# Expert loads in another slot order, and layer 0's state matmuls moved later in the program order

**Trace summary.** How to read it: one execution, slowest core, us unless ns; L and a number is a source line. 1 busy time by engine, 2 the same in 40 slices (tenths; PEclk the granted TensorE clock), 3 DMA queues, 4 the chain that set the end, 5 groups by cost and what they waited for, 6 DMA issues and landing times.

```text
span 1715.6 us, 25534 instructions
## 1 busy us (share of the span) xinstructions
PE 1662.2 (97%) x9976; PEld 1376.2 (80%) x9976; DVE 1173.9 (68%) x1512; ACT 914.6 (53%) x1190; POOL 146.0 (9%) x180
## 2 busy tenths in 40 slices
PE   9999789999999899999999999999999999999999
PEld 7766677999998677999866787878878787878787
DVE  5653721677667454444546889888797979888897
ACT  3352521543327243434333768777676868677774
POOL 1104000000000013322022200000000000000111
PEclk9999889999999999999889999999999999999999
DMA  8932703554423320000044989899897979899893
GB/s 343 375 135 82 280 29 110 224 189 166 147 88 110 132 104 1 2 2 2 2 178 181 407 363 398 358 380 405 328 422 310 430 307 428 352 379 370 366 423 139
DMA packets 41096, 405.02 MB, mean 236 GB/s; under 512 B 4784, under 2 KB 5072, under 8 KB 11664
## 3 DMA queue, kind: packets, MB, share of 16 engines
q1 hardware_dynamic: 34336, 372.64, 53.9%
q0 software_dynamic: 6672, 31.14, 4.5%
HBM read 379.49 MB, written 26.30 MB: 237 GB/s over the span
## 4 chain that ended last, share of the span: by engine, by line
PE 90%; DVE 6%; ACT 2%; issue 1%; POOL 0%; DVEq 0%; ACTq 0%; POOLq 0%
PE ps L2314 86%; DVE rest_ring L2121 1%; PE ps L3079 1%; PE ps L2774 1%; PE ps L2722 1%; DVE arena L1665 0%; DVE arena L1539 0%; PE ps L2516 0%; ACT arena L1248 0%; DVE arena L1678 0%; ACT arena L1261 0%; PE ps L3032 0%; DVE arena L1561 0%; DVE arena L1544 0%; POOL ring L922 0%
## 5 line engine op out<-in xcount | busy, mean ns | idle before, releaser
L2314 PE MATMUL ps<-head,hsel 128*128 128x512 f32 x1408 | 457.9, 396 | 2.7 <-DVE rest_ring L2121 2.7
L2314 PEld LDWEIGHTS ps<-head,hsel 128*128 128x128 f32 x1408 | 264.3, 188 | 61.5 <-DVE rest_ring L2121 7.7
L2121 DVE TENSOR_TENSOR rest_ring<-ring,head 128x2048 fp32r<-128x2048 f32 x128 | 291.0, 2284 | 13.6 <-ACT head L1400 13.6
L2314 PE MATMUL ps<-arena,ring 128*128 128x288 f32 (+9 forms) x1408 | 261.8, 351 | 6.0 <-DVE arena L2064 1.7
L1400 ACT ACTIVATE head<-ring 128x2048 fp32r<-128x2048 f32 x128 | 243.1, 1913 | 19.2 <-DMA ring<-in_moe_w 19.1
L2314 PEld LDWEIGHTS ps<-arena,ring 128*128 128x128 f32 (+4 forms) x1408 | 202.4, 190 | 59.5 <-issue 7.4
L2314 PE MATMUL ps<-rest_ring,hsel 128*128 128x512 f32 x512 | 199.7, 390 | 0.0
L2314 PE MATMUL ps<-head,actT_split 128*128 128x512 f32 x512 | 169.2, 394 | 6.5 <-issue 5.6
L2314 PE MATMUL ps<-rest_arena,head 128*128 128x288 f32 x704 | 174.7, 296 | 0.0
L2314 PE MATMUL ps<-rest_arena,rest_ring 128*128 128x288 f32 x528 | 155.5, 294 | 0.0
L2314 PE MATMUL ps<-h,ring 128*128 128x288 f32 (+2 forms) x624 | 133.5, 370 | 1.8 <-DVE h L1510 1.8
(11 more groups left out here) (387 smaller groups left out, 2481.6 us busy)
## 6 DMA issues: line engine op xcount, KB each, us to landing
ring<-in_moe_w SPq DMA_DIRECT2D x64, 2048.0 KB, 12.2
ring<-in_moe_w SPq DMA_DIRECT2D x64, 1024.0 KB, 7.9
arena<-in_moe_w SPq DMA_DIRECT2D x24, 2048.0 KB, 11.2
arena<-in_moe_w SPq DMA_DIRECT2D x24, 1024.0 KB, 6.6
ring<-in_ffn_w SPq DMA_DIRECT2D x11, 2048.0 KB, 7.6
ring<-in_ffn_w SPq DMA_DIRECT2D x11, 1024.0 KB, 5.0
moe_rows<-arena POOLq DMA_DIRECT2D x1, 6656.0 KB, 34.0
ring<-in_w_in SPq DMA_DIRECT2D x2, 3072.0 KB, 12.9
```

What stands on the lines that cost most here:

```text
L2121: V.tensor_tensor(mrest[s][:, o:o + w], mslot[s][:, o:o + w], mhead[c % 2][:, o:o + w].bitcast(F32), ALU.subtract).then_inc(sem("gu_split" ...
L2314: return nc.tensor.matmul(o, l, r, start=start, stop=stop, skip_group_check=skip)
```

**Timings so far.**

| what | before |
|---|---|
| median of 3 runs | 1718.44 us (1717.28 to 1719.15) |
| the profiled execution | 1717.28 us, span 1715.6 us |
| PE / PEld busy | 1662.2 us (97%) / 1376.2 us (80%) |
| DVE / ACT / GpSimd busy | 1173.9 / 914.6 / 146.0 us |
| DMA moved | 405.02 MB, mean 236 GB/s |
| the chain that ended last | PE 90%, DVE 6%, ACT 2% |

**Reference program.**

```python
h = _rms(x, W['norm_mix'][layer])
if layer % 2 == 0:
    out, s1, c1, k1, v1 = _ssd_swa_mixer(h, ssm[ie], conv[ie], ...)
    x = x + out
    x = x + _swiglu(_rms(x, W['norm_ffn'][layer]), ffn_gate, ffn_up, ffn_down)
else:
    out, S1, sh1 = _rwkv7_mixer(h, wkv[io], shift[io], ...)
    x = x + out
    x = x + _moe(_rms(x, W['norm_ffn'][layer]), router, moe_gate, moe_up, moe_down)
# _moe: logits = h @ router; top 2 of 8; gates = softmax(top 2)
#       y = sum over experts e of combine[..., e] * (silu(h @ wg[e]) * (h @ wu[e])) @ wd[e]
```

**Patch.** It has these parts:

- The four chunk slots are used in another order: chunks 0, 1, 2 go to ring slots 2, 1, 0 and chunk 3 to the arena (before: arena, 2, 1, 0). So chunk 0 waits for `WR3`, chunk 1 for `WR7` and the last state add, chunk 2 for the store of the wkv state, chunk 3 for the token norm `N4`; each is one gate later than before.
- The head split of chunk 0 moves on ACT from behind `WR2` to behind `WR6`, its rest split on DVE from between `WR2` and `WR5` to behind the token selection. The split of chunk 1 moves behind the first tokens' own split on both engines.
- The squares for the last norm go to another buffer.
- In layer 0, `QN 0` comes ahead of `Q 4`, `R 1` behind it, and `FS 4`, `FS 8`, `FS 12` each move to a later place in the list. The store of the first half of the SSM state is issued by GpSimd ahead of the second half's decays.

```diff
-        mslot = [ar[:, 0:SLOT], slot(2), slot(1), slot(0)]
-        mrest = [rest_arena[:, :]] + [rest_ring[:, i * SLOT:(i + 1) * SLOT] for i in (2, 1, 0)]
+        mslot = [slot(2), slot(1), slot(0), ar[:, 0:SLOT]]
+        mrest = [rest_ring[:, i * SLOT:(i + 1) * SLOT] for i in (2, 1, 0)] + [rest_arena[:, :]]
@@ the list of layer 0
         l0("Q", 3)
+        l0("QN", 0)
+        l0("Q", 4)
         l0("R", 1)
-        l0("QN", 0)
         l0("FS", 0)
-        l0("Q", 4)
-        l0("FS", 4)
         l0("Q", 5)
         l0("YS")
-        l0("FS", 8)
+        l0("FS", 4)
         l0("S", 0)
...
         l0("YQ")
-        l0("FS", 12)
+        l0("FS", 8)
         l0("O", 0)
...
         l0("PT", 1)
         l0("YR")
+        l0("FS", 12)
         l0("O", 1)
@@ the queue that issues the loads
-            sp.wait_ge(sem("yg_ready"), 5)
+            emptied(sp, base["WR3"])
             slot_freed()
             load_part(0, 0, 0, "gu")
             load_part(0, 0, 0, "dn")
-            emptied(sp, base["WR3"])
+            emptied(sp, base["WR7"])
+            emptied(sp, base["sS15"])
             slot_freed()
             load_part(0, 0, 1, "gu")
             load_part(0, 0, 1, "dn")
-            emptied(sp, base["WR7"])
-            emptied(sp, base["sS15"])
+            sp.wait_ge(sem("s_wkv_out"), 16)
             slot_freed()
             load_part(0, 0, 2, "gu")
             load_part(0, 0, 2, "dn")
-            sp.wait_ge(sem("s_wkv_out"), 16)
+            emptied(sp, base["N4"])
             slot_freed()
             load_part(0, 0, 3, "gu")
             load_part(0, 0, 3, "dn")
@@ GpSimd
-            for g in range(2):
                 pool.wait_ge(sem("sssm_ready"), DB * (g + 1))
                 pool.dma_start(out["s_ssm"][g], W(f"ssm{g}")).then_inc(sem(f"ssm{g}_out"), 16)
@@ ACT
-                A(aT[:, k, :], x[:, k, :], ACT.Square).then_inc(sem("sq_ready"), 1)
-                if k == 2:
+                A(xi[0][:, k, :], x[:, k, :], ACT.Square).then_inc(sem("sq_ready"), 1)
+                if k == KT - 2:
                     heads(0, 0, "gu", range(4))
...
                 if first:
-                    heads(j, 1, "gu", range(2))
                     for u in range(2):
                         token_heads(j, u)
                 else:
                     heads(j, 0, "gu", range(4))
                     rows_out(j)
-                    heads(j, 1, "gu", range(2))
+                heads(j, 1, "gu", range(2))
@@ DVE (sum_squares and PE's norm matmuls read xi[0] in place of aT)
-                if 1 < m < 6:
-                    rests(0, 0, "gu", range(m - 2, m - 1))
...
-            rests(0, 1, "gu", range(2))
+            rests(0, 0, "gu", range(4))
             for u in range(2):
                 token_rests(0, u)
+            rests(0, 1, "gu", range(2))
```

More of the change, by code:

```diff
@@ L2142, in _ @@
                 if 1 < m < KT - 1:
-                    sum_squares(aT, 32, m - 1)
-                if 1 < m < 6:
-                    rests(0, 0, "gu", range(m - 2, m - 1))
+                    sum_squares(xi[0], 32, m - 1)
                 if m == KT - 2:
-                    sum_squares(aT, 32, m)
-            sum_squares(aT, 32, KT - 1)
+                    sum_squares(xi[0], 32, m)
+            sum_squares(xi[0], 32, KT - 1)
             g = base["RL"]
@@ L2980, in _ @@
             pe.wait_ge(sem("sq_summed"), 3)
-            squares = aT.rearrange("p k t -> p (k t)")
             for c in range(3):
-                ins = mm(bank(g)[:, c:c + 1], squares[:, c * P:(c + 1) * P], C("ones")[:, 0:1], c == 0, c == 2, skip=True)
+                ins = mm(bank(g)[:, c:c + 1], xi2[:, c * P:(c + 1) * P], C("ones")[:, 0:1], c == 0, c == 2, skip=True)
             done(ins, g)
```

**Estimate beforehand.** PE was taken to set the end nearly everywhere, busy 97% of the span and 90% of the chain. 1718.4 + 4.4 (experts) + 2 (layer 0), less a little absorbed, gave 1723.5 us, between 1717 and 1729 us.

**Effect.** Run time went up by 0.82%.

The changed kernel takes 1732.7 us in the median (1729.2 to 1736.0), the kernel before 1718.5 us: a ratio of 1.0082, with a 95% interval of 1.0069 to 1.0095. It is 14 us slower, beyond the forecast's range.

What follows compares the result with a forecast made beforehand.

Steps and rivals of the forecast that it cites:

- PE's wait for the third chunk of weights (chunk 2): Start of the experts: chunk 2's first piece ready near 957.3 us, PE there at 952.9 us; costs 4.4 us.
- Splitting chunk 0 later should be free: Start of the experts: the later split of chunk 0 costs nothing, as PE gathers tokens meanwhile.
- The loads catch up afterwards: Experts: later chunk loads make up the delay, because the queue mostly waits for slots that PE frees; no cost.
- Layer 0, the adds behind the norm: Layer 0: last four DVE adds delay awaited scores by 3.6 us, less about 1.5 us given back; plus 2 us.
- Both signs: Layer 0: a gain of about 1.5 us where PE is full, and a slip of 3.6 us by four adds.
- The first store's earlier issue ends no wait: Layer 0: issuing the store of the state's first half earlier ends no wait; no time was counted for it.
- Less a little that may be absorbed: Whole kernel: a small unsized deduction from 1718.4 + 4.4 + 2, giving 1723.5 us.
- The strongest way to the other side: Layer 0 and experts: earlier queries close most PE waits, 184 to 212 us, chunk 2 lands sooner; 1714 us; faster by over 0.2%: 0.15.
- The other half: Start of the experts: chunk 2's load lands some us sooner, part of the way to 1714 us.

Runs made afterwards that it cites:

- third kernel: Layer 0's new list alone against the kernel before, GpSimd's second decays waiting for the first half's adds, first store behind them: 1721.8 us, ratio 1.0028.

**Why the prediction was wrong: the direction held, and three costs were put at nothing.**

The direction (slower) and the two places, the start of the experts and layer 0's mixer, were right. The forecast was 5 us of loss and the measurement 14 us, a ratio of 1.0082 (1.0069 to 1.0095). The main cause is that PE comes to wait for work that now stands later in another engine's order, or in a full stretch of the DMA engines, and then runs at half the clock for a while. In the traces layer 0 loses 8.1 us and the start of the experts 9.2 us. With only the expert stage's part of the change the kernel took 1726.8 us (9.3 us lost), with only layer 0's part 1723.4 us (5.7 us lost). Three steps failed: the forecast had nothing for the half clock behind a wait, nothing for chunk 1's later split on DVE, and nothing for GpSimd's later multiplications.

- **PE's wait for the third chunk of weights (chunk 2).** The prediction counted 4.4 us: a request when the state's store has landed, about 8 us for the load, one ACT piece and half of a DVE pair, against the time at which PE gets there. The trace shows 4.46 us, but that the number fits so well is luck. Set back by the 7.8 us that the changed kernel is late at the token selection, the request came as forecast (953.15 us less 7.8 is 945.3). The first rest was ready 1.4 us later than forecast, since the load took about 9 us, and PE got there 1.4 us later too: it had first waited 0.93 us for an activation, which the prediction had not. And the wait was only half of the stage's 9.2 us.
- **What a wait of PE leaves behind.** This failed step was put at nothing. After the 4.46 us the granted clock was 0.50 for some 6 us, the lower of the two levels, 1.2 GHz, and chunk 2's 24 matmuls took 8.4 us, not 5.7. So 2.7 us more hang on the wait. By the Trainium skill ("TensorE: Matmul & The Clock Gate", Part 1), the array's clock is halved when PE has been idle; the rows behind this wait agree.
- **"Splitting chunk 0 later should be free."** For chunk 0 by itself the trace shows no cost. But the change moves chunk 1's split too, behind the tokens' own split, and the prediction put that at nothing: this step failed. With nothing but the splits moved the kernel took 1721.2 us, 3.4 us more than before. DVE had done chunk 1's rests while PE gathered the tokens. Now they come right ahead of 4.8 us of small operations on DVE, and chunk 2's rests stand behind both, so PE waits 0.92 us for an activation and 1.86 us for chunk 2's first rest, and the clock behind that falls to 0.50 (960 to 962 us). The prediction looked at whether the work fits behind its inputs, not at what stands behind it in the same engine's order.
- **"The loads catch up afterwards."** They do, from the fourth chunk on: behind chunk 2 PE waits for no weights. But before that the DMA engines are full. Requesting chunk 2 right behind chunk 1 instead of behind the state's store gave back only 3 of 9.3 us (1723.9 us), as the load then took 20 us: 8.4 MB pass at 430 GB/s. The kernel before had sent one chunk, 3.1 MB, from 881.6 us on, and from 890 to 900 us its DMA engines were only 7% busy. With chunk 2 requested early and most of the state's 2 MB store left out as well, 3.3 us of loss remained (1721.8 us), the splits' share. In the traces, from the token selection to the transposes of chunk 3, the parts are 3.6 us for the splits, 2.7 for the loads that are now in a full stretch, and 3.1 for the request behind the store, in sum 9.4.
- **Layer 0, the adds behind the norm.** The prediction counted a gain of 1.5 us and a delay of 3.6 us (the four adds take 3.75 us in its own row), in sum 2 us lost. With the new list, but GpSimd's order as before, the kernel took 1719.1 us, ratio 1.0010 (0.9998 to 1.0023), which agrees. In its trace the first PT step is 1.9 us earlier than before and the third 1.0 us later, so the delay between them was 2.9 us. The adds' share was shown by moving these four ahead of the norm's column sums, where DVE is idle: 1715.2 us, ratio 0.9980 (0.9969 to 0.9990), with the third PT step 4.2 us earlier. Both signs held, and the sizes within 1 us. The gain by the earlier queries is real: this version is 0.2% faster than the kernel before.
- **"The first store's earlier issue ends no wait."** True, and beside the point; this is the step that failed in layer 0. The store of the state's first half stands ahead of the second half's decays in GpSimd's program. The new list alone moves these decays from 154 to 160 us, and the store ahead of them moves them on to 173 us, onto the first scores. There a DVE operation of 128 x 8 took 5.01 us for 0.17, and PE waited 5.01 us for what hung on it. With the decays early again and the store under way at the same time, the operation took 0.17 us, PE's wait was 0.55, and about 4 us came back. The hold is not always that long: with the same overlap and the store last, it was 1.5 us in two pieces, and that kernel still lost 4.8 us, most of it in its trace by the half clock in the sample scores (13.83 us for 10.61). What sets the length of the hold stays open.
- **The clock in layer 0.** This was left out as well. The 128 narrow matmuls of the sample scores took 10.4 us before, 13.8 in the changed kernel's trace and 11.4 in that of layer 0's part alone. What decides it was not tried. Only one execution of each kernel has a trace, but over the changed kernel's executions the time goes with the mean granted clock: 1730.0 us in the mean of the five at 0.981, 1733.7 us in the mean of the ten at 0.978.
- **"Less a little that may be absorbed."** The two terms of the forecast add up to 1724.8 us, and 1.3 us were taken off for this. Nothing of the kind showed: each part of the change lost more than its term.

The strongest way to the other side had a true half: the earlier queries do shorten layer 0. It did not come out, as GpSimd's decays took it away. The other half, a load of chunk 2 that lands some us sooner, did not happen.

**What to carry to other kernels.**

When work moves in an engine's program, list what then stands behind it on that engine, for every engine that walks the list. Here a store put ahead of GpSimd's multiplications moved them by some 12.5 us onto DVE's critical operations, and splits that had all the time in the world themselves delayed the next chunk's. A load taken out of a stretch with idle DMA engines joins the others where they are full: there a load lands when all bytes ahead of it and beside it have passed at the engines' rate, not after its own landing time. Count for each new PE wait of some us also the matmuls behind it at half the clock; here that made 4.5 us into 7.

**What the runs showed of the hardware.**

- While GpSimd ran elementwise operations on SBUF, some DVE operations that work on SBUF alone were held: 0.17 us became 5.01 in two kernels (in the changed one with GpSimd's eight operations from 173.1 to 181.3 us), and in a third kernel two others took 0.98 and 0.91 us. DVE's adds with an input from PSUM and its reductions kept their times beside such multiplications (in the third kernel four adds in 1.94 us, reductions in 0.69 and 1.21 us). The kernel before has it as well: four DVE operations of 128x288 with two SBUF inputs took 5.04 us while GpSimd multiplied and the DMA engines stood idle, and 1.81 us in the changed kernel, without GpSimd; PE waited only 0.53 us for what came behind them. The Trainium skill ("GPSIMD Engine Reference", section 1, Specifications) says that GpSimd shares its SBUF interfaces with VectorE, with contention for DVE instructions that have two SBUF inputs or run in a two-port mode; the 128 x 8 operation of 5.01 us (a maximum of two SBUF inputs) is of the first kind, and the trace agrees.
- Waits of PE of 1.9 to 4.5 us were followed by stretches at half the clock. The granted clock was 0.50 from 960 to 962 us behind a wait of 1.86 us, 0.50 from 958 to 960 us behind one of 2.44 us, and 0.50 from 966 to 972 us behind the one of 4.46 us. Each of the three had another wait of 0.9 us shortly ahead of it.
- The clock can fall while PE is busy: in the sample scores of the kernel before PE was busy all the time from 222 to 230 us (128 narrow matmuls back to back), and the granted clock was 0.74 in the first 4 us and 0.50 in the next. A wait of 2.62 us had ended at 218.7 us, and from 218 to 222 us the clock was still 1.00. Whether the fall goes back to that wait or to the narrow matmuls is not shown.
- A 2 MB load took about 20 us with 6.3 MB more on the engines; eleven loads of the same size in the dense SwiGLU of the kernel before took 7.6 us in the median.
